# Low parts of the projection weights on VectorE, between the modulation rows, with four raw weight buffers

**Trace summary.** How to read it: one execution, slowest core, us unless ns; L and a number is a source line. 1 busy time by engine, 2 the same in 40 slices (tenths; PEclk the granted TensorE clock), 3 DMA queues, 4 the chain that set the end, 5 groups by cost and what they waited for, 6 DMA issues and landing times.

```text
span 1826.5 us, 19540 instructions
## 1 busy us (share of the span) xinstructions
PE 1552.2 (85%) x7134; PEld 850.2 (47%) x7134; DVE 729.1 (40%) x861; ACT 377.7 (21%) x563; POOL 411.5 (23%) x175
## 2 busy tenths in 40 slices
PE   0259979687879899699999999999999999999996
PEld 0237757565654377554334434443444344344433
DVE  4979889687994330541220122022112211220223
ACT  1024323342332444211011101110110111111112
POOL 0028868686750658100000000000000000000000
PEclk9959989898889999789999999999999999999999
DMA  8977756876668877238999999999999999999991
GB/s 274 383 282 258 284 188 219 290 258 220 220 217 265 308 290 253 116 161 360 405 384 417 398 407 409 392 405 399 416 386 405 399 416 384 406 402 384 391 401 65
DMA packets 119630, 589.72 MB, mean 323 GB/s; under 512 B 17567, under 2 KB 17569, under 8 KB 73772
## 3 DMA queue, kind: packets, MB, share of 16 engines
q1 hardware_dynamic: 109576, 582.53, 81.4%
q10 hardware_dynamic: 10022, 6.77, 1.2%
HBM read 587.17 MB, written 2.10 MB: 323 GB/s over the span
## 4 chain that ended last, share of the span: by engine, by line
PE 62%; issue 19%; POOL 11%; DVE 4%; DMA 2%; ACT 2%; DVEq 0%; POOLq 0%; ACTq 0%
PE bank L751 60%; POOL rounded_wl L1074 11%; DMA arena<-in_ada_w_dram 2%; PE bank L1033 1%; ACT arena L717 1%; DVE arena L1471 1%; DVE arena L1456 1%; ACT arena L710 1%; DVE arena L1462 0%; DVE arena L1381 0%; ACT arena L715 0%; PE bank L851 0%; DVE arena L1386 0%; PE bank L931 0%; DVE arena L1520 0%
## 5 line engine op out<-in xcount | busy, mean ns | idle before, releaser
L751 PE MATMUL bank<-arena 128*64 128x512 f32 (+7 forms) x5030 | 1074.7, 516 | 103.9 <-DVE arena L1471 30.2
L751 PEld LDWEIGHTS bank<-arena 128*64 128x64 f32 (+3 forms) x5030 | 471.0, 159 | 684.7 <-issue 511.9
L1074 POOL TENSOR_TENSOR rounded_wl<-w_units,rounded_wh 128x1024 fp32r<-128x1024 f32 x144 | 385.3, 2695 | 258.8 <-ACT rounded_wh L527 258.0
L1119 POOL TENSOR_TENSOR arena<-arena 128x2048 f32<-128x2048 f32 x1 | 4.5, 4550 | 1074.3 <-DVEq L1474 1074.3
L751 PE MATMUL bank<-rounded_wh,rounded_hh 128*128 128x512 f32 x448 | 186.5, 416 | 62.1 <-POOL rounded_wl L1074 61.6
L527 ACT ACTIVATE rounded_wh<-w_units 128x1024 fp32r<-128x1024 f32 x144 | 147.1, 1054 | 352.1 <-DMA w_units<-in_w_in_dram 291.0
L1478 DVE TENSOR_TENSOR arena<-arena,bank 64x512 f32<-64x512 f32 x32 | 22.1, 692 | 423.0 <-ACT arena L710 423.0
L1484 DVE COPY arena<-bank 64x1024 f32<-64x1024 f32 x32 | 39.3, 1227 | 370.5 <-PE bank L751 370.5
L751 PE MATMUL bank<-rounded_wl,rounded_hh 128*128 128x512 f32 x448 | 180.6, 403 | 0.0
L751 PE MATMUL bank<-rounded_wh,rounded_hl 128*128 128x512 f32 x448 | 179.4, 400 | 0.0
L751 PEld LDWEIGHTS bank<-rounded_wh,rounded_hh 128*128 128x128 f32 x448 | 87.7, 196 | 95.0 <-POOL rounded_wl L1074 75.7
(11 more groups left out here) (185 smaller groups left out, 738.2 us busy)
## 6 DMA issues: line engine op xcount, KB each, us to landing
arena<-in_w_dram SPq DMA_DIRECT2D x256, 1024.0 KB, 10.9
arena<-in_w_dram SPq DMA_DIRECT2D x64, 2048.0 KB, 8.3
w_units<-in_w_in_dram SPq DMA_DIRECT2D x56, 1024.0 KB, 5.1
arena<-in_ada_w_dram SPq DMA_DIRECT2D x56, 736.0 KB, 5.6
arena<-in_ada_w_dram SPq DMA_DIRECT2D x32, 1024.0 KB, 7.6
arena<-in_ada_w_dram SPq DMA_DIRECT2D x32, 760.0 KB, 4.2
w_units<-in_w_out_dram SPq DMA_DIRECT2D x16, 1024.0 KB, 5.7
arena<-in_x_dram ACTq DMA_DIRECT2D x2, 1024.0 KB, 7.1
```

The lines of the kernel that those rows point to most:

```text
L751: return pe.matmul(o, l, r, start=start, stop=stop, skip_group_check=True)
L1074: pool.tensor_tensor(WL[:, gq % 4], src, WH[:, gq % 4].bitcast(F32), ALU.subtract).then_inc(lo_done, 1)
```

**Timings so far.**

| | us |
|---|---|
| median of 3 runs | 1836.96 |
| lowest and highest | 1833.16, 1839.34 |
| span of the profiled execution | 1826.5 |
| busy: TensorE, VectorE, ScalarE, GpSimd | 1552.2, 729.1, 377.7, 411.5 |

**Computes.**

```python
mod = silu(c) @ ada_w + ada_b                       # 6 x 2048: sh1, sc1, g1, sh2, sc2, g2
h = rms_norm(x, norm_pre_mix) * (1 + sc1) + sh1
proj = h @ w_in                                     # 2048 x 7168, and 8 forget columns
ret = silu(rg) * layer_norm(retention(rope(rq), rope(rk), rv)) * ret_gn_w
fox = head_rms(forgetting_attention(head_rms(fq) * qn, head_rms(fk) * kn, fv, log_f)) * fox_on_w
x = x + g1 * rms_norm(concat(ret, fox) @ w_out, norm_post_mix)
h = rms_norm(x, norm_pre_ffn) * (1 + sc2) + sh2     # then routed experts, top 2 of 32
x = x + g2 * rms_norm(moe(h), norm_post_ffn)
```

**Patch.**

- `low` moves from GpSimd to VectorE. Four low parts come before the modulation columns (AHEAD = 4). In `rows` two low parts stand before each row pair, always four granules ahead of the pair's own. Low parts 112 to 115 stand in attention steps 20 to 23, the rest in a loop beside the output projection, which also takes in two vector products of that stage.
- WR has four units: two new ones where x stood (`w_units_x` at 0 KB) and the two old ones. The input projection uses all four, the output projection the old two.
- SP waits for `xs_done` before the first unit, and issues `ada` in another order: in the loop over passes each weight unit is followed by one `ada`, four row pairs later than before (the last four of pass it-1, then the first four of pass it).
- x is loaded a second time, after the late rows and before the third unit of w_out, and VectorE waits for it before `x1`.

```diff
+AHEAD = 4
-    plain_at = {"w_units": (48, 2 * 4 * CH), "h_columns": (137, KC * S)}
+    plain_at = {"w_units": (48, 2 * 4 * CH), "w_units_x": (0, 2 * 4 * CH), "h_columns": (137, KC * S)}
-    WR = plain["w_units"][:, :].rearrange("p (u j n) -> p u j n", u=2, j=4)
+    w_pairs = [plain[n][:, :].rearrange("p (u j n) -> p u j n", u=2, j=4) for n in ("w_units_x", "w_units")]
+    WR = [w_pairs[u // 2][:, u % 2] for u in range(4)]
...
         def win(chunk, u, first=False):
             if not first:
-
-                sp.wait_ge(lo_done, 8 * chunk + (2 * u - 2))
-            sp.dma_start(WR[:, u % 2], win_v[:, 4 * u:4 * u + 4, bass.ds(chunk * CH, CH)]).then_inc(wr_in[u % 2], 16)
+                sp.wait_ge(lo_done, 8 * chunk + (2 * u - 6))
+            sp.dma_start(WR[u], win_v[:, 4 * u:4 * u + 4, bass.ds(chunk * CH, CH)]).then_inc(wr_in[u], 16)
...
+        sp.wait_ge(xs_done, 2)
+        for u in range(4):
             win(0, u, first=True)
         for k in range(2):
             ada(0, k, first=True)
...
+        for u in range(4):
+            win(1, u)
+            if u >= 2:
+                ada(0, u)
         with sp.Fori(1, 7) as it:
-            iteration(it)
+            for k in range(8):
+                win(2 * it + k // 4, k % 4)
+                if k < 4:
+                    ada(it - 1, k + 4)
+                else:
+                    if k == 4:
+                        abias(it)
+                    ada(it, k - 4)
+        for k in range(4, 8):
+            ada(PASSES - 1, k)
...
+        sp.wait_ge(lo_done, 2 * 54)
+        for tt in range(TT):
+            sp.dma_start(X[:, tt, :], x_v[:, tt, :]).then_inc(x_again, 16)
         for n in range(2, 16):
...
+        def low(n, gq):
+            dve.wait_ge(hi_done, n + 1)
+            u = 2 + gq // 2 % 2 if isinstance(n, int) and n >= 112 else gq // 2
+            src = WR[u][:, 2 * (gq % 2):2 * (gq % 2) + 2, :]
+            tt_(WL[:, gq % 4], src, WH[:, gq % 4].bitcast(F32), ALU.subtract).then_inc(lo_done, 1)
...
+        for gq in range(AHEAD):
+            low(gq, gq)
         dve.wait_ge(hcol_psum, 2)
...
             for k in range(8):
+                for gq in range(2 * k + AHEAD, 2 * k + AHEAD + 2):
+                    if not (isinstance(ps, int) and 16 * ps + gq >= 8 * 14):
+                        low(16 * ps + gq, gq % 8)
                 dve.wait_ge(aring_in[k % 2], 64 * ps + (16 * (k // 2) + 16))
...
+            if 20 <= k < 20 + AHEAD:
+                low(112 + k - 20, k - 20)
...
+        for n in range(AHEAD, 32):
+            low(112 + n, n % 8)
+            if n == 12:
+                dve.wait_ge(late_copied, 2)
+                dve.wait_ge(nw_in, 32)
+                stt(SC2B, SC2B, 1.0, NW, ALU.add, ALU.mult).then_inc(nw_used, 1)
+                dve.wait_ge(nw_used, 2)
+            if n == 24:
+                y_gated(0)
+                y_gated(1)
+        y_gated(2)
+        y_gated(3)
...
+        dve.wait_ge(x_again, 32)
         x1(0)
```

More of the change, by code:

```diff
@@ L276, in build @@
     aring_in = [sem(f"ada_rows_in{u}") for u in range(2)]
-    wr_in = [sem(f"w_unit_in{u}") for u in range(2)]
+    wr_in = [sem(f"w_unit_in{u}") for u in range(4)]
+    x_again = sem("x_in_again")
     crow_in = [sem(f"late_rows_in{u}") for u in range(2)]
@@ L333, in build @@
     NU = len(units)
-    ADA_AT = ((0,), (1,), (), (2,), (3, 4), (5,), (6,), (7,))
     SPREAD_AT = 1
@@ L398, in _ @@
             ada(0, k, first=True)
[L399 to L410, removed]
-        with sp.Fori(1, 7) as it:
-            iteration(it)
+        for u in range(4):
+            win(1, u)
+            if u >= 2:
+                ada(0, u)
+        with sp.Fori(1, 7) as it:
+            for k in range(8):
[8 more added lines that the diff above has]
+            ada(PASSES - 1, k)
         def wout(n):
             sp.wait_ge(lo_done, 2 * (56 + n) - 2)
-            sp.dma_start(WR[:, n % 2], wout_v[:, 4 * (n % 4):4 * (n % 4) + 4, (n // 4) * CH:(n // 4 + 1) * CH]).then_inc(wr_in[n % 2], 16)
+            sp.dma_start(WR[2 + n % 2], wout_v[:, 4 * (n % 4):4 * (n % 4) + 4, (n // 4) * CH:(n // 4 + 1) * CH]).then_inc(wr_in[2 + n % 2], 16)
         late_col = 2 * D + MOD_EARLY
@@ L523, in high @@
                 act.wait_ge(part_used, n - 3)
+            out_w = isinstance(n, int) and n >= 112
+            u = 2 + gq // 2 % 2 if out_w else gq // 2
             if gq % 2 == 0:
-                act.wait_ge(wr_in[gq // 2 % 2], (2 * n - 2 * gq) * 2 + (16 * (gq // 4) + 16))
-            src = WR[:, gq // 2 % 2, 2 * (gq % 2):2 * (gq % 2) + 2, :]
+                act.wait_ge(wr_in[u], 16 * (15 + (n - 112) // 4) if out_w else 2 * n + (16 - 2 * gq))
+            src = WR[u][:, 2 * (gq % 2):2 * (gq % 2) + 2, :]
             act.activation(WH[:, gq % 4], src, ACT.Copy).then_inc(hi_done, 1)
@@ L1069, in _ @@
     def _(pool):
[L1070 to L1078, removed]
         def key_bias(h):
@@ L1106, in _ @@
                 ret_gate((h - 4) // 2)
[L1107 to L1115, removed]
         pool.wait_ge(g2_done, 1)
@@ L1356, in _, with y_gated @@
         stt(G1B, G1B, 0.0, NW, ALU.add, ALU.mult).then_inc(nw_used, 1)
[L1357 to L1361, removed]
+        def y_gated(cc):
             for tt in range(TT):
```

**After the run.** Run time went down by 3.4%.

| | before | after |
|---|---|---|
| median (lowest to highest), us | 1835.06 (1831.34 to 1839.34) | 1769.39 (1765.55 to 1771.61) |
| span of the profiled execution | 1826.5 | 1769.6 |
| first granule to the last granule's end | 403.4 | 340.9 |
| from there to the first output granule | 109.9 | 117.8 |
| from the first output granule to the end | 1177.9 | 1177.7 |

The ratio of the times is 0.9662 [0.9635, 0.9689]. The forecast was 1773 us, with a range of 1758 to 1806.

The account below looks back on a forecast made before the run. Input projection, 403.6 us, was held up mainly by TensorE waiting for GpSimd's low parts; 335.4 forecast. With -68.2 + 3.7 + 0.5 = -64 us the span becomes 1762.5, plus 10.5 around it 1773 us; range 1758 to 1806.

Parts of the forecast that it names:

- The low part and the row product: Input projection on VectorE: a low part takes 1.25 us with its gap, a row product 0.98 us alone.
- Rival 3: Input projection: low part dear on VectorE, at 2.58 us stage 454 us, time 1892; 0.06 together with a collision behind it.
- Rival 4: The serial loop adds an unseen delay, so the gain is only 5 to 30 us, time 1820; chance 6%.
- Plain passes: Input projection: per pair of granules VectorE needs 4.54 us, TensorE 5.45, so TensorE is the bound.
- rival 1: Input projection: DMA sets the pace through `ada`, 4.8 us more per pass, 24 in five, time 1797; chance 14%.
- Gate and squares: Passes 5 and 6 of input projection: VectorE's extra work stalls TensorE 16.6 us, plus 1.5 us of low clock.
- Rotary: Input projection: rotary work of 8.7 us after the rows of two passes stalls TensorE 2.9 us, twice, 5.8 us.
- the floor of 311.5: Input projection: 112 granules at full clock, 305 us, plus six `spread` steps, 6.4 us; least time for the stage.
- rival 2: Input projection: clock stays low in the ten stalled pairs, 27 us more, time 1800; chance 8%.
- Tail: End of input projection: VectorE is free for the heads' copies 7.4 us after the stage, before 3.7; cost 3.7 us.
- Attention: Attention stage: four low parts, 5 us, on VectorE in steps where it idles; cost 0.5 us, bounds 0 and 5.
- Start, output projection, x again: Start: low parts hidden, bound 5 us; output projection at its floor, no gain; second x load hidden, 0 to 6 us.

Follow-up runs that it names:

- c: Changed kernel with GpSimd also doing an unneeded 128x1024 subtraction that reads SBUF beside granules 0 to 79; 1855.44 us, one run.
- d: Changed kernel with GpSimd also doing an unneeded 128x1024 memset, which only writes, beside granules 0 to 79; 1777.31 us, one run.
- run a: Changed kernel with the low parts back on GpSimd, keeping four raw units, SP's new order and the second x load; 1827.87 us, 0.9986 of before.
- run f: Changed kernel without the gate work of pass 5, so part of the layer isn't computed; 1748.91 us, 0.9568 of before.
- z: Changed kernel with rotary between row pairs, gate over passes 4 and 5, squares on ScalarE, `acc_done` before its piece; 1756.49 us, 0.9619 of before.
- b: Changed kernel with only the two old raw units, SP issuing weights and rows in turn, x still loaded twice; 1771.44 us, 0.97 of before.
- e: Changed kernel with `acc_done` announced right after a pass's last row product, ahead of the last gate piece; 1763.43 us, 0.9675 of before.
- g: Changed kernel with x loaded once more, 2 MB, four w_out units later in the output projection; 1768.17 us, 0.9671 of before.
- run r: Changed kernel with rotary in pieces of two products behind row pairs 2 to 7 of passes 2 and 3; 1766.12 us, 0.9667 of before.

**Why the prediction came out right.**

The mechanism held, and the terms for the low part, the row product and the DMA with it. The sum came as near as it did partly by luck, as the last point shows.

- *The low part and the row product.* Predicted 1.25 and 0.98 us; measured 1.24 and 1.23 (by buffer), and 0.985. Rival 3, the dear low part, is false. Runs c and d show that a GpSimd product that reads SBUF slows the row products and a write doesn't, and run a that the change's other parts don't bring the gain. Rival 4, a delay from the serial loop, has no wait or gap that would speak for it: the plain passes below run without one.
- *Plain passes.* Predicted: TensorE is the bound. From 135 to 225 us it has no wait at all. The window here, 50 us of plain passes, is fully busy at full clock:

```profile
180.00:230.00 50.00, 50.00 (x219) 40.80 (x218) 40.21 (x41) 21.47 (x21) 0.00 (x0) 1.00 0.95 327
```

- *DMA (rival 1).* The same line has the queues at a share of 0.95 and 327 GB/s, and TensorE waits for none of it. The prediction had 41 us of traffic in a pass of 44.7, a share of 0.92. Rival 1 is false, with as little room as forecast.
- *Gate and squares.* Predicted 16.6 and 1.5 us; run f measures 15.6, or 18.9 against the first profile. The sum is right, its make-up isn't. The prediction had five pairs wait for low parts; in fact four waits for low parts make 5.2 us, and 7.8 us fall on the `spread`, because `acc_done` stands behind the last gate piece. The prediction followed the low parts only and left out that the `spread` has a deadline of its own.
- *Rotary.* Predicted two stalls of 2.9 us; measured 3.36 and the same again. What was mis-sized is the clock behind them, which the prediction put at nothing. (It took the price of the 2.32 us wait as 1.7 us; by the rows that it cites, busy time times the missing share is 2.68 x 0.15 + 5.00 x 0.19 = 1.35.)

```profile
235.00:240.00 5.00, 2.69 (x9) 2.13 (x10) 4.26 (x5) 0.05 (x1) 0.00 (x0) 0.84 0.08 10
240.00:245.00 5.00, 5.00 (x20) 4.05 (x19) 4.72 (x6) 1.36 (x2) 0.00 (x0) 0.81 0.99 360
...
430.00:435.00 5.00, 2.76 (x5) 1.67 (x6) 4.34 (x5) 0.00 (x0) 0.00 (x0) 0.50 0.71 275
435.00:440.00 5.00, 5.00 (x21) 4.06 (x20) 4.54 (x5) 1.06 (x1) 0.00 (x0) 0.86 0.81 259
...
285.00:290.00 5.00, 2.63 (x6) 2.15 (x7) 4.27 (x5) 0.11 (x1) 0.00 (x0) 0.62 0.07 9
290.00:295.00 5.00, 5.00 (x17) 3.91 (x17) 4.72 (x5) 1.06 (x1) 0.00 (x0) 0.69 0.99 356
...
400.00:425.00 25.00, 19.64 (x83) 14.92 (x81) 24.27 (x28) 8.56 (x9) 0.00 (x0) 1.00 0.72 263
```

  (The first two stand behind the first rotary, the second two behind the `spread` of pass 5, the third two behind the second rotary. The last is the gate's pass.)

  Busy time times the missing share of the clock over the six windows is 6.0 us: the clock took that instead of 1.5, 3.9 of it behind rotary and 2.1 behind the `spread` of pass 5. Against it the waits came to 19.7 us instead of 22.4. The rest of TensorE's busy time, 321.2 - 6.0 = 315.2 us, is 3.7 above the floor of 311.5. That is the floor's own error and not the clock's, and no run divides it up: in z, where the clock never fell, TensorE is busy 314.5 us of the stage. Together 4.5 - 2.7 + 3.7 is the miss of the stage, 340.9 against 335.4. In the second profile of the same kernel the clock took 2.7 us, and the stage has 3.3 us less.
- *The clock in the stalled pairs (rival 2)* is false. After the waits of 1.6 us, 7.3 us apart, the clock stays at 1.00 from 400 to 425 us, the last line above. It fell after the wait of 7.81 us, after the first of 3.36 us, after the second in some profiles and not in others, and, in the kernel before, after one of 2.32 us. The Trainium skill (TensorE: Matmul & The Clock Gate, HAM oscillation) tells of a kernel that pays the slow start at each burst behind a wait of some us; here the 1.6 us waits show no such price, and the longer ones do, though the second rotary wait not in every execution.
- *Tail.* Predicted 3.7 us, measured 5.3: VectorE's first copy of the heads comes 9.4 us after the last granule, before 4.1. The last row pair waited 2.66 us for its DMA, which the prediction put at nothing. `ada` has two buffers: this load could start only when the pair two before had given its buffer back, and took 4.74 us (470.34 to 475.07). Then TensorE idled 4.13 us, and its transposes ran at the low clock (0.74 and 0.58 of full in the 5 us windows from 475 and 480 us).
- *Attention.* Predicted 0.5 us, measured 2.6. One of its four low parts took 2.62 us, beside one of the two GpSimd products of this shape left in the stage, the same sharing as in c:

```profile
568.39 2.62 DVE L1121 TENSOR_TENSOR rounded_wl<-w_units,rounded_wh 128x1024 fp32r<-128x1024 f32 x1
```

```profile
567.56 2.37 POOL L1082 TENSOR_TENSOR arena<-arena 128x1024 f32<-128x1024 f32 x1
```

  That explains 1.4 us at most. The rest can't be told from scatter. Seven profiles with the same code in this stage (the two of the changed kernel, b, d, e, f, g) took 106.2 to 115.1 us where the kernel before took 105.9. In them TensorE waits 11.5 to 17.6 us for the DMAs of the late rows (before: 12.4; in the two profiles of the changed kernel: 15.7 and 15.5). No run isolates these waits.
- *Start, output projection, x again.* The start came out 2.1 us better than nothing: with GpSimd idle, the 16 products that form `h_columns` took 5.26 us, and 7.42 before. The output projection measured 94.0 us in both by the same two points, and run g's further load of x there is free. (The prediction's 640.3 us is the end of the record that holds both unit issues, not the start of the second; nothing hangs on it.)
- *The sum.* Between the profiles the span fell by 56.9 us, forecast were 64. The medians fell by 65.7, and the ratio gives 62. The profiled execution after took 1770.93 us, 1.3 over its span; the 10.5 us that the prediction put around the span were, if the time outside the span was the same before, mostly the distance of one quick execution from its median. Without them the sum would have been 1764 us for an execution that took 1770.93: a miss of 7 us in the terms above, which these 10.5 us hid in the 1773. That 1773 and 1769 lie so close is luck to this extent; 1764 would still have been in the range.

**What to carry to other kernels.**

When GpSimd and VectorE both read SBUF here, treat the sum of their instructions' times as an upper bound of what the stage needs, as if one engine ran them. By that sum the expectation for run a had 402 us, and 394 were measured; for c it gave 100 to 160 us more, and 85 were measured. Moving products of 2.6 us from GpSimd to the busier VectorE made VectorE's busy time fall. Before adding buffers, ask whether the producer behind them can go faster (run a: four buffers, no gain; run b: two, all of it, with a new order). And when late work is spread out, look for each consumer's own room: the ring had four granules of it, the `spread` next to it hardly one microsecond (run r).

**What the runs showed of the hardware that was not expected.**

- A GpSimd memset of 128x1024 (956 ns), 80 of them, slowed VectorE's two-input products by nothing (985 ns in both), while 80 products of the same shape (2343 ns) made the stage 85 us longer.
- Waits of 1.6 us in every 7.3 us did not lower TensorE's clock (1.00 over 25 us). Of the two waits of 3.2 to 3.4 us behind rotary the first did in all nine profiles that have both, the second in four of them only: 0.62 and 0.69 in the windows with it and behind it in one execution of the changed kernel, 1.00 and 1.00 in another. In the first of them busy time times the missing share of the clock, over the four rotary windows, is 0.4 + 1.0 + 1.0 + 1.6 = 4 us, beside 6.7 us of waiting.
- So two executions of one kernel with the same waits differed by 3.3 us in one stage, and an edit worth 3 us (run e) can't be read from one profile of each before the clock behind each wait has been compared.
